# The inverse root of every norm as one power on GpSimd, and GpSimd's requests in another order

### What does this kernel compute?

```python
def rms_norm(x, g):
    return x * lax.rsqrt(jnp.mean(x * x, axis=-1, keepdims=True) + EPS) * g
def layer_norm(x, g, b):
    mu = jnp.mean(x, axis=-1, keepdims=True)
    var = jnp.mean(jnp.square(x - mu), axis=-1, keepdims=True)
    return (x - mu) * lax.rsqrt(var + EPS) * g + b
def conformer_conv(h, ...):
    a, g = jnp.split(h @ w1 + b1, 2, axis=-1)
    u = causal_depthwise_conv(a * jax.nn.sigmoid(g), w_dw) + b_dw   # width 31
    return jax.nn.silu(layer_norm(u, ln_g, ln_b)) @ w2 + b2
def swiglu_ffn(h, w_gate, w_up, w_down):
    return (jax.nn.silu(h @ w_gate) * (h @ w_up)) @ w_down
for i in range(2):
    h = rms_norm(x, norm_mix_g[i]) * (1.0 + sc_m) + sh_m
    x = x + (1.0 + g_m) * (conformer_conv(h, ...) if i == 0 else multiscale_pool(h, ...))
    h = rms_norm(x, norm_ffn_g[i]) * (1.0 + sc_f) + sh_f
    x = x + (1.0 + g_f) * swiglu_ffn(h, w_gate[i], w_up[i], w_down[i])
return rms_norm(x, final_g)
```

### What does the change do?

ScalarE now only adds the epsilon while it copies the mean square out of its bank (for `a3` VectorE adds it with the variance). GpSimd raises the result to the power -0.5 in place, over all columns in one operation. The table loads around the root and both halves of the reciprocal are gone. GpSimd works through its queue in order, so its weight requests are moved in the list of steps to right behind the step that frees their slot (`behind`), the second weight piece is requested later, and two requests of modulation weights (`ada` 4 and 5) move from ahead of the list into it.

```diff
+def behind(steps):
+    out = [s for s in steps if s[0] != "rc"]
+    for t, freed in WEIGHTS_BEHIND:
+        i = out.index(t)
+        if i < out.index(freed):
+            out.remove(t)
+            out.insert(out.index(freed) + 1, t)
+    return out
...
+WEIGHTS_BEHIND = [(("wt",) + RING[r], ("mix", NTL - 1, NCH - 1) if r == 8 else
+                   ("dn",) + RING[max(i for i in range(r) if RING_SLOT[i] == RING_SLOT[r])] + (NTL - 1, NCH - 1))
+                  for r in range(3, len(RING))] + [(("wt", 0, 2), ("pw2", NTL - 1, NCH - 1))]
...
-    out += sq("a1", 1) + nxt[:3] + [("mods", 0)] + nxt[3:] + [("mods", 1), ("der", 0, "sh"), ("bw", 0)]
+    out += sq("a1", 1) + nxt[:3] + [("mods", 0)] + nxt[3:] + [("mods", 1), ("ada", 4), ("ada", 5), ("der", 0, "sh"), ("bw", 0)]
...
-    out += [("rc", "a3", 0), ("w2", 1), ("ada", 11), ("wt", 0, 0), ("wt", 0, 1)]
+    out += [("rc", "a3", 0), ("w2", 1), ("ada", 11), ("wt", 0, 0)]
...
+            tracks.append(([("wt", 0, 1)], 0.3, 0.3))
...
+                def inverse_root(s):
+                    _, k, j = s
+                    n = ncols(k, j)
+                    rs = rs_buf(k)
+                    if s == of("rt")[0]:
+                        e.wait_ge(dve_const.sem, 3)
+                    if k == "a3":
+                        e.wait_ge(dve_var.sem, dve_var.at[j, 1])
+                    else:
+                        e.wait_ge(act_ms.sem, act_ms.at[s])
+                    e.tensor_tensor(rs[:, :n], rs[:, :n], NEGHALF.to_broadcast([128, n]), ALU.pow).then_inc(pool_rs.sem, 1)
...
-                ada(4)
-                ada(5)
...
-                    if k != "a3":
-                        e.activation(DUM[:, 0, of("rt").index(s):][:, :1], EPSB, AF.Sqrt)
...
-                        e.activation(DUM[:, 1, of("rt").index(s):][:, :1], EPSB, AF.Sqrt)
-                        e.wait_ge(dve_var.sem, dve_var.at[j, 1])
-                        e.activation(rs[:, :n], rs[:, :n], AF.Sqrt, bias=EPSB[:, 0:1]).then_inc(act_rt.sem, 1)
                     else:
-                        e.activation(rs[:, :n], bank_of(("st", k, j))[:, :n], AF.Sqrt, bias=EPSB[:, 0:1]).then_inc(act_rt.sem, 1)
-                    if k != "fin" or j < NTL - 1:
-                        e.activation(DUM[:, 2, of("rt").index(s):][:, :1], EPSB, AF.Sigmoid if k == "a1" else AF.Silu)
+                        e.activation(rs[:, :n], bank_of(("st", k, j))[:, :n], AF.Identity, bias=EPSB[:, 0:1]).then_inc(act_ms.sem, 1)
...
-                        e.tensor_tensor(rs[:, :n], bank_of(("var", k, j))[:, :n], rs[:, :n], ALU.subtract).then_inc(dve_var.sem, 1)
-                    e.wait_ge(act_rt.sem, act_rt.at[s])
-                    e.reciprocal(rs[:, :n // 2], rs[:, :n // 2])
-
-                def recip_rest(s):
-                    _, k, j = s
-                    n = ncols(k, j)
-                    rs = rs_buf(k)
-                    e.reciprocal(rs[:, n // 2:n], rs[:, n // 2:n]).then_inc(dve_rs.sem, 1)
+                        e.scalar_tensor_tensor(rs[:, :n], bank_of(("var", k, j))[:, :n], EPS, rs[:, :n], ALU.add,
+                                               ALU.subtract).then_inc(dve_var.sem, 1)
...
-                        e.wait_ge(dve_rs.sem, dve_rs.at["rc", k, j])
+                        e.wait_ge(pool_rs.sem, pool_rs.at["rt", k, j])
```

More of the change, by code:

```diff
@@ L133 @@
 AFTER = 0.25
+RING = [(L, p) for L in (0, 1) for p in range(NP)]
+RING_SLOT = [0, 1, 2, 0, 1, 2, 1, 2, 0, 1, 2, 0]
+WEIGHTS_BEHIND = [(("wt",) + RING[r], ("mix", NTL - 1, NCH - 1) if r == 8 else
+                   ("dn",) + RING[max(i for i in range(r) if RING_SLOT[i] == RING_SLOT[r])] + (NTL - 1, NCH - 1))
+                  for r in range(3, len(RING))] + [(("wt", 0, 2), ("pw2", NTL - 1, NCH - 1))]
 EARLY = [("pw1", 0, 0), ("pw1", 1, 0)]
@@ L272, in order @@
     j = NTL - 1
-    return out + ffn_unit(None, before, "fin") + norm("fin", j)[:3] + [("y", j, c) for c in range(NCH)]
+    return behind(out + ffn_unit(None, before, "fin") + norm("fin", j)[:3] + [("y", j, c) for c in range(NCH)])
 def build_nc():
@@ L329, in build_nc @@
         EPSB = view(carve(4), [1], F32)
+        NEGHALF = view(carve(4), [1], F32)
         RS = [view(carve(NMAX * 4), [NMAX], F32) for _ in range(2)]
@@ L371, in build_nc @@
         PSB = [ps[:, b * 512:(b + 1) * 512] for b in range(8)]
-        DUM = view(carve(3 * 30 * 4), [3, 30], F32)
         def pv(name, i=0, n=1):
@@ L408, in build_nc @@
         UNIT_I = {u: i for i, u in enumerate(UNITS)}
-        RING = [(L, p) for L in (0, 1) for p in range(NP)]
-        RING_SLOT = [0, 1, 2, 0, 1, 2, 1, 2, 0, 1, 2, 0]
         def sem(name):
@@ L437, in build_nc @@
         act_mean = Ev(sem("act_mean"), TILES)
-        act_rt = Ev(sem("act_rt"), of("rt"))
+        act_ms = Ev(sem("act_ms"), [s for s in of("rt") if s[1] != "a3"])
         act_tb = Ev(sem("act_tb"), TBS)
@@ L443, in build_nc @@
         act_q = Ev(sem("act_q"), of("q"))
-        dve_const = Ev(sem("dve_const"), range(4))
+        dve_const = Ev(sem("dve_const"), range(5))
         dve_mod = Ev(sem("dve_mod"), of("mods"))
@@ L449, in build_nc @@
         dve_var = Ev(sem("dve_var"), [(j, i) for j in TILES for i in range(2)])
-        dve_rs = Ev(sem("dve_rs"), of("rc"))
+        pool_rs = Ev(sem("pool_rs"), of("rt"))
         dve_cen = Ev(sem("dve_cen"), [s for s in of("ln") if s[1] < 2])
@@ L675, in _ @@
                         weights(s[1], s[2])
+                    elif s[0] == "rt":
+                        inverse_root(s)
                     elif s[0] == "ln" and s[1] >= 2:
@@ L702, in bank_free @@
                         elif t[0] == "st":
-                            e.wait_ge(act_rt.sem, act_rt.at[("rt",) + t[1:]])
+                            e.wait_ge(act_ms.sem, act_ms.at[("rt",) + t[1:]])
                         else:
@@ L721, in mods @@
                     if s == of("mods")[0]:
-                        e.wait_ge(dve_const.sem, 4)
+                        e.wait_ge(dve_const.sem, 5)
                     bank_free(s)
@@ L1101, in bias, with variance @@
                     e.tensor_tensor(B1E[:, 4 * b:4 * b + 4], bank_of(s)[:, 0:4], pv("b1", 4 * b, 4), ALU.add).then_inc(dve_b1.sem, 1)
-                def recip(s):
+                def variance(s):
                     _, k, j = s
@@ L1151, in ln @@
                     if c == 0:
-                        e.wait_ge(dve_rs.sem, dve_rs.at["rc", "a3", j])
+                        e.wait_ge(pool_rs.sem, pool_rs.at["rt", "a3", j])
                     tb = TB[TBS_I[s] % 2]
@@ L1215, in final @@
                     if c == 0:
-                        e.wait_ge(dve_rs.sem, dve_rs.at["rc", "fin", j])
+                        e.wait_ge(pool_rs.sem, pool_rs.at["rt", "fin", j])
                     e.wait_ge(act_sq.sem, act_sq.at["sq", "fin", j, c])
@@ L1222, in _ @@
                 e.memset(EPSB, EPS).then_inc(dve_const.sem, 1)
+                e.memset(NEGHALF, -0.5).then_inc(dve_const.sem, 1)
                 e.wait_ge(d_pv, 16)
@@ L1234, in _ @@
                     elif s[0] == "rt":
-                        recip(s)
-                    elif s[0] == "rc":
-                        recip_rest(s)
+                        variance(s)
                     elif s[0] == "sc":
```

### Where does the old version spend its time?

How to read it: one execution, slowest core, us unless ns; L and a number is a source line. 1 busy time by engine, 2 the same in 40 slices (tenths; PEclk the granted TensorE clock), 3 DMA queues, 4 the chain that set the end, 5 groups by cost and what they waited for, 6 DMA issues and landing times.

```text
span 1413.8 us, 23868 instructions; the slowest of 8 cores (1404.5 to 1413.8 us)
## 1 busy us (share of the span) xinstructions
PE 1294.0 (92%) x8312; PEld 724.7 (51%) x8312; DVE 767.0 (54%) x1231; ACT 537.6 (38%) x985; POOL 68.3 (5%) x101
## 2 busy tenths in 40 slices
PE   2699987679999999999999978889999999999996
PEld 1346654235555555555555544555555555555552
DVE  2356643656666644444444566678444444445767
ACT  2452577776544311111112677886111111113343
POOL 1000000021020000000000000000000000000000
PEclk9889998779999999999999999999999999999998
DMA  9995773860002307569330031135050402200222
GB/s 201 243 150 85 131 127 61 144 117 1 1 1 32 58 1 123 91 93 140 78 58 1 1 55 36 24 69 88 3 90 1 68 1 29 39 1 1 51 92 97
DMA packets 51025, 94.86 MB, mean 67 GB/s; under 512 B 20448, under 2 KB 42080, under 8 KB 42976
## 3 DMA queue, kind: packets, MB, share of 16 engines
q0 software_dynamic: 17680, 74.51, 30.7%
q1 hardware_dynamic: 33232, 18.83, 5.6%
HBM read 144.11 MB, written 8.39 MB: 108 GB/s over the span
## 4 chain that ended last, share of the span: by engine, by line
PE 77%; ACT 6%; DVE 5%; DMA 5%; issue 4%; SPq 1%; POOL 1%; DVEq 0%; ACTq 0%; POOLq 0%
PE ps L825 21%; PE ps L814 20%; PE ps L840 19%; DMA sb<-adaw 4%; PE ps L772 3%; PE ps L769 3%; PE ps L800 3%; PE ps L786 2%; PE ps L753 2%; ACT sb L933 1%; DVE sb L1209 1%; ACT sb L983 1%; PE ps L854 1%; PE ps L726 1%; SPq L549 1%
## 5 line engine op out<-in xcount | busy, mean ns | idle before, releaser
L1209 DVE SCALAR_TENSOR_TENSOR sb<-ps,sb 128x416 f32<-128x416 f32 (+2 forms) x560 | 347.4, 638 | 35.6 <-PE ps L800 10.4
L814 PE MATMUL ps<-sb 128*128 128x416 bf16 (+2 forms) x1760 | 355.0, 343 | 4.3 <-ACT sb L983 3.9
L825 PE MATMUL ps<-sb 128*128 128x416 bf16 (+2 forms) x1760 | 352.1, 341 | 0.0
L840 PE MATMUL ps<-sb 128*128 128x416 bf16 (+2 forms) x1760 | 346.6, 336 | 5.2 <-DVE sb L1209 3.3
L1203 DVE TENSOR_TENSOR sb<-ps,sb 128x416 bf16<-128x416 f32 (+2 forms) x220 | 128.5, 584 | 401.8 <-PE ps L825 367.4
L1015 ACT ACTIVATE sb<-ps 128x416 f32<-128x416 f32 (+2 forms) x220 | 112.0, 510 | 565.6 <-PE ps L814 561.8
L814 PEld LDWEIGHTS ps<-sb 128*128 128x128 bf16 x1760 | 169.7, 97 | 147.9 <-issue 10.5
L825 PEld LDWEIGHTS ps<-sb 128*128 128x128 bf16 x1760 | 168.5, 96 | 143.6 <-issue 2.3
L840 PEld LDWEIGHTS ps<-sb 128*128 128x128 bf16 x1760 | 168.5, 97 | 139.3 <-issue 9.7
L933 ACT ACTIVATE sb<-sb 128x416 bf16<-128x416 f32 (+5 forms) x240 | 120.9, 537 | 98.9 <-DVE sb L1209 42.5
L983 ACT ACTIVATE sb<-sb 128x416 bf16<-128x416 f32 (+2 forms) x120 | 85.9, 730 | 49.7 <-DVE sb L1133 49.5
(11 more groups left out here) (68 smaller groups left out, 747.8 us busy)
## 6 DMA issues: line engine op xcount, KB each, us to landing
sb<-adaw POOLq DMA_DIRECT2D x24, 1024.0 KB, 10.9
sb<-wg POOLq DMA_DIRECT2D x8, 1024.0 KB, 10.4
sb<-wu POOLq DMA_DIRECT2D x8, 1024.0 KB, 16.8
sb<-wd POOLq DMA_DIRECT2D x8, 1024.0 KB, 21.2
sb<-x POOLq DMA_DIRECT2D x4, 1664.0 KB, 57.4
sb<-w POOLq DMA_DIRECT2D x6, 1024.0 KB, 19.5
y<-sb SPq DMA_DIRECT2D x3, 1664.0 KB, 5.6
sb<-sb SPq DMA_DIRECT2D x48, 65.5 KB, 3.1
```

The source lines that it names most:

```text
L814: m = e.matmul(cols(pair_banks(s)[0], n), ring[slot_of(L, p)][0][:, kc, fi * 128:(fi + 1) * 128], uv(k, j, kc), start=kc == 0, stop=kc == ...
L825: m = e.matmul(cols(pair_banks(s)[1], n), ring[slot_of(L, p)][1][:, kc, fi * 128:(fi + 1) * 128], uv(k, j, kc), start=kc == 0, stop=kc == ...
L840: m = e.matmul(bank_of(s)[:, :n], ring[slot_of(L, p)][2][:, fi, do * 128:(do + 1) * 128], z[:, fi, :n], start=fi == 0, stop=fi == nf - 1)
L1209: e.scalar_tensor_tensor(xv(k, j, c), cols(bank_of(s), n), gate, xv(k, j, c), ALU.mult, ALU.add).then_inc(dve_x.sem, 1)
```

### How fast was the old version?

| what | value |
|---|---|
| median of 3 runs | 1422.0 us (1416.55 to 1429.78) |
| profiled execution: time, span of the slowest core | 1415.59 us, 1413.8 us |
| TensorE busy | 1294.0 us (92%) |
| VectorE busy | 767.0 us (54%) |
| ScalarE busy | 537.6 us (38%) |
| GpSimd busy | 68.3 us (5%) |
| granted TensorE clock, mean of a core | 0.960 to 0.967 |

### What did the forecast say?

The prediction took TensorE to bound the kernel, 1294 us busy of 1413.8. From 1422 us it took 11 for waits in middle norms and 5 for crowded and first norms, and added 2 at the end: 1408 us, range 1388 to 1446.

### Did it help?

The edit cost 129.4% of the run time.

The kernel after the change took 3249.5 us (median of 4 runs, 3246.2 to 3323.9) against 1419.3 us before (median of 4 runs): ratio 2.294, 95% interval 2.288 to 2.299. The run of 3323.9 us is left out of the ratio, since the cores of one die ran at a lower clock in it. The prediction was 1408 us with a range of 1388 to 1446.

What follows compares the result with a forecast made beforehand.

Steps and rivals of the forecast that it cites:

- the price of the power: GpSimd's power in each norm, 128x416 fp32: no row prices it; loosely 4 to 6 us, several subtractions of 1.09 us.
- The slack of a middle norm: Between statistics and first scaling, slack takes up a 1 us longer path; 10 to 12 us won from TensorE's 19.3 us waits.
- The last norm: At the kernel's end, the path from root's start to first scaling, 3.6 us before, gets 2 us longer: 2 us lost.
- The work taken away: Some 87 us each off ScalarE and VectorE, mostly hidden under TensorE; gains counted as 11 and 5 us.
- The requests: GpSimd's weight requests in their new order: nothing won or lost.
- The way to the other side: Power of 10 us or more, VectorE stands at first scaling, 2 us in each of 25 norms: 1445 us; slower 0.27.

### Why was the prediction wrong?

**The main cause.** The power on GpSimd takes 66.1 us for a norm, some 0.16 us for each column, and VectorE, which works in order, waits for it in front of the steps that free TensorE's banks: 1710 us of waits in a kernel that became 1830 us longer. With the same operation as a multiplication (0.88 us), nothing else of the schedule changed, the kernel took 1385.9 us; with the power it took 3249.5 us. The 30 powers are 1957 us longer than the 30 multiplications, and the 1864 us between the two kernels are 95% of that.

**The step that failed: the price of the power, 4 to 6 us a norm.** It measured 66.1 us. I had worked it out as "several" of a subtraction of 1.09 us on GpSimd. It is 61 times that subtraction, and 76 times the multiplication with the very same operands (66.6 against 0.878 us for 416 columns). A subtraction's time holds no bound from above for a power, and no row of the trace before had one. An unpriced operation, thirty times over and each time with VectorE and TensorE waiting behind it, should have set the range; mine ended at 1446 us. The Trainium skill (GPSIMD Engine Reference, 4.1 Engine selection) puts elementwise add, multiply and maximum on VectorE, with GpSimd about 2 times slower for two inputs. The trace agrees for the subtraction: GpSimd took 1.09 us for it in the later tiles, and VectorE 0.58 us in the first two, here in the kernel before:

```profile
L1158 DVE TENSOR_TENSOR sb<-sb 128x400 f32<-128x400 bf16 (+1 forms) x16 | 9.2, 576 | 0.3 <-DVE sb L1119 0.2
```

**The slack of a middle norm: wrong too, so 1408 us would not have come at the assumed price.** The prediction expected 10 to 12 us won from TensorE's waits for the normalised chunks with some 5 us on GpSimd. With the power on 26 columns only and a multiplication on the rest (4.48 us, 5.3 us with the rest) the kernel took 1435.0 us: within the range, but slower than before instead of faster. That wait was 20.3 us, as long as before (19.3 us). It shrinks to 11.0 us only with 0.88 us on GpSimd. The prediction gave every middle norm slack and summed one norm at a time. In the run with 26 columns VectorE stood for GpSimd at 20 of the 30 norms, 74.6 us in all, the longest for 8.37 us where two norms lie close together and the second power waits behind the first. Of each further us on GpSimd in every norm, the kernel became 0.37 us longer between 0.9 and 5.3 us, and 0.97 to 1.00 us beyond. Read off the first of these slopes, an estimate, the new path ties with the old at about 3.9 us on GpSimd (1385.9 + 0.37 x 30 x 3.0 = 1419).

**The last norm: right at a price of some 5 us.** From the start of ScalarE's operation to the first scaling it took 3.6 us before and 6.2 us with 5.3 us on GpSimd (1421.20 to 1427.39 us), so 2.6 us more where 2 were predicted. With the full power it took 67.5 us.

**The work taken away: worth more than predicted, but only with a short path.** With table loads, root and reciprocals gone and a GpSimd step of 0.88 us in their place, the kernel is 32.8 us faster than before; the prediction had 16 us for the gains. The power on 26 columns relieves ScalarE and VectorE of the same work (busy 451.6 and 689.9 us, against 452.5 and 691.1 us with the multiplication), and that kernel is 16 us slower than the kernel before. So the relief alone doesn't pay for a path that is 1.5 us longer: from ScalarE's operation to the first scaling of a norm under load it is 4.7 us before, 6.2 us with 5.3 us on GpSimd (1400.89 to 1407.08 us) and 1.8 us with the multiplication (1357.63 to 1359.43 us). VectorE stood 57.1 us before its reciprocals in the kernel before, waiting for the root, and 4.5 us for GpSimd's results with the multiplication. What of the 32.8 us is the shorter path and what the freed engines, no run separates. Much of it came where the norms are crowded: between 690 and 960 us TensorE was busy 257.3 us with the multiplication against 244.2 us before, and between 250 and 440 us 176.8 against 169.3 us.

**The requests: right.** The kernel before with nothing but their new order took 1416.1 us, 0.2% less than without it; the prediction gave them nothing.

**The way to the other side: right in kind, far off in size.** The prediction named a power of 10 us or more with VectorE standing at the first scaling, and gave 1445 us, because TensorE's banks would hide 3 of 5 further us and the loss would be 2 us in each of 25 norms. Its own terms give more: 1422 + 2 x 25 - 16 = 1456 us, above the end of its range. By the slope of 0.97 from 5.3 us on, the kernel would take about 1572 us with 10 us on GpSimd (1435 + 4.7 x 30 x 0.97, an estimate). So next to nothing of the time beyond 5.3 us is hidden.

No run here has the power on VectorE.

### What carries over to other kernels?

An operation that no row of the trace prices is not "a few times" its neighbour: the range must cover its being fifty times as long, or it is measured alone first, by its slope over two widths. Before a step is moved to an idle engine, compare the length of the whole detour with the length of the path that it replaces, since an engine's low busy share says nothing about how long one operation takes. When an engine that works in order waits for it, everything behind in its queue waits too; to price such a step, put a cheap operation in its place with the same semaphores and see what is left.

### What did the runs show of the hardware?

- A power of fp32 on GpSimd takes some 0.16 us for each column of 128 partitions: 4.48 us for 26 columns, 16.95 us for 104, 66.6 us for 416. That is 0.160 us a column between 26 and 104, 0.159 us between 104 and 416, and at most about 0.3 us beside the columns (4.48 - 26 x 0.160). The widest had the mean squares and variances in them, the two others these scaled or shifted to 1 and above, and one slope fits all three.
- A multiplication by a broadcast constant on GpSimd takes 0.878 us for 416 columns, less than the subtraction of two tiles in the same run, 1.12 us.
- A result of GpSimd was taken up by VectorE 0.17 us after its end (1375.92 + 0.88 to 1376.97 us in the run with the multiplication), so the handover itself is cheap.
- The slower clock after a stop hardly grew with the stop: TensorE's busy time was 1286.7, 1296.0, 1336.5 and 1333.5 us with 0.9, 5.3, 17.6 and 66.1 us on GpSimd for each norm, so powers four times as long cost its matmuls no more.
